# Stick-breaking attention: the weight exponentials of the last turn move from behind the logarithms of the new scores to ahead of them

## The chip, the cores and the metric

One core of one Trainium2 chip runs the whole program in one launch. The metric is the device time in microseconds; lower is better. The engines are called as the profile calls them: PE is TensorE, ACT is ScalarE, DVE is VectorE, POOL is GpSimd, SP issues the DMAs. Each engine takes its instructions strictly in the order in which the program lists them, and waits at semaphores.

## The reference, cut to what matters

Two layers are applied to 1024 prompt rows and 32 sample rows of width 1024, all in float32. Layer 0 is a differential attention, layer 1 a stick-breaking attention; each is followed by a gated mixing step. The change lies in layer 1 alone:

```python
z = jnp.einsum('bqhd,bkhd->bhqk', qb, kf) * (B_DH ** -0.5)
valid = k_pos[None, :] < qpb[:, None]
log_keep = jnp.where(valid, jax.nn.log_sigmoid(-z), 0.0)
after = lax.cumsum(log_keep, axis=3, reverse=True) - log_keep
a = jnp.where(valid, jnp.exp(jax.nn.log_sigmoid(z) + after), 0.0)
return jnp.einsum('bhqk,bkhd->bqhd', a, vf)
```

There are 16 heads of 64. The prompt has no past, the sample 512 past keys. `log_sigmoid(-z)` is minus a softplus, which the kernel takes as max(z, log(1 + exp(min(z, 40)))).

## The kernel before, in words

The program runs phase by phase: norm, layer 0 (`la_` in the profile), mix, norm, layer 1 (`stick_layer`, `lb_`), mix. Float32 products on PE are made of three matmuls of split operands (a high part, and a low part that is the rest), so DVE makes a cast and a subtraction for each operand that is split.

`stick_layer` walks over 8 groups of two heads; a hardware loop covers the first seven, the eighth is written out apart. Within a group work goes in 14 turns, i = 0 to 13 (`for i in range(NP + 1)`, one such loop for each engine). Turn i starts pair i of `PAIRS`, which is a block of 128 keys against a stretch of queries, for both heads: pairs 0 to 3 are keys 0 to 3 for the first 512 queries (512, 384, 256 and 128 queries wide), pair 4 is key block 0 for the second 512, pair 5 the sample (both heads in one instruction, 320 wide), pairs 6 to 8 key blocks 1 to 3 (512 wide), pairs 9 to 12 key blocks 4 to 7 (512, 384, 256 and 128). Pairs 0 to 3 and 9 to 12 are on the diagonal and have a mask product more on DVE (L1269).

The order of each engine in turn i is written out by hand:

- PE: the scores of pair i (L1471; it waits for `lb_a` of pair i - 2, whose PSUM bank it takes over), the values of pair i - 2 (L1529), then for pair i - 1 the prefix sums on top of the scores for head 0 and head 1 (`after`, L1493; each waits for that head's low half), the column sums (L1504), and last dense projection work (L103): in turns 0 to 2 tiles of this group, in turns 3 to 5 the gate, in turns 6 to 13 tiles of the next group (half a tile in 6, 7, 12 and 13, a whole one in 8 to 11). The eighth group has nothing to project in turns 6 to 13.
- DVE: the two clamps (L1250, from PSUM; each waits for the scores), the sum of an older pair (L1320), then for head 0 softplus (L1263, waits for the logarithm), cast (L1300) and low half (L1302), and the same for head 1. Behind these come gate pieces and the split of weights (L1229, L1234), and the low half of turned tiles (L1239). In the eighth group it splits the weights of the next stage instead (L1366).
- ACT: the two exponentials of the clamped scores (L1090), the two logarithms (L1095), in turns 4 to 6 an exponential and a logarithm of the gate (L1125, L1127), then the two weight exponentials of pair i - 1 (`weights`, L1105, PSUM to `lb_a`, which wait for `after` of that pair), the `keep` exponential (L1114), and behind them copies of weights, tiles and gates.
- POOL: the scaling of the output by `keep` (L1401), once per turn where there is one, and the gate product (L1406).
- SP: loads of weights and stores, which wait for what DVE and ACT have split or copied.

Exponential and logarithm come from one table set, loaded once ahead of the layer.

Of the kernel before, what the change touches and what calls it, by code (L numbers as in the profile page):

```python
# [106 lines left out]
def out_weights(h, part, k):  # L107

    return h[part][:, :, :].rearrange("p k n -> p (k n)")[:, k * D:(k + 1) * D]
# [777 lines left out]
def stick_layer(nc, top, name, h, w_in, k_past, v_past, k_out, v_out, o_dram, w_out, ident, masks, stage):  # L887
# [6 lines left out]
    NP, N, SPLIT = len(PAIRS), len(UNITS), len(UNITS) - 1  # L894
# [12 lines left out]
    units = lambda i: [s for s, x in enumerate(UNITS) if x[0:2] == PAIRS[i]]  # L907
# [7 lines left out]
    def span(c, b):  # L915

        q = max(0, b * P - c * QC)
        return q, QC - q, b >= 4 * c

    diagonal = sum(c < 2 and b >= 4 * c for c, b, _ in UNITS)  # L920
    with ExitStack() as ctx:
# [138 lines left out]
        @block.scalar  # L1060
        def _(act):
            act.preload_act_table_set("natural_log_exp_and_others")
            act.wait_ge(S["fill"], 1 + 1)

            def split_w(g, k):
                act.wait_ge(S[f"w_loaded{k % STAGES}"], Count(table, g).nth(f"w_loaded{k % STAGES}", 16 * (k // STAGES + 1)))
                act.activation(w[0][:, k, :], raw_w(k), ACT.Copy).then_inc(S["w_high"], 1)

            def split_gate(g, half_):
                act.wait_ge(S["gw_loaded"], Count(table, g).nth("gw_loaded", 16 * (half_ + 1)))  # L1070
                act.activation(wg[0][:, 4 * half_:4 * half_ + 4, :], raw_gate, ACT.Copy).then_inc(S["gw_high"], 1)

            def tokens(at, t):

                n = TILES[t][1]
                act.wait_ge(S["pj_tok"], at.nth("pj_tok", t + 1))
                act.activation(tok[0:n, t, 0:P], pj[0:n, t % 2, 0:P], ACT.Copy, scale=DH ** -0.5)
                act.activation(tok[0:n, t, P:], pj[0:n, t % 2, P:NQ], ACT.Copy).then_inc(S["tok_ready"], 1)

            def turned_high(at, t):  # L1080
                act.wait_ge(S["turned"], at.nth("turned", t + 1))
                act.activation(qk[0][:, :, tile_cols(t)], turned_bank(t), ACT.Copy).then_inc(S["turned_high"], 1)

            def body(r, more):
                at, ahead = Count(table, r), Count(table, r + 1)

                def exp(s):
                    x = views(s)[1]
                    act.wait_ge(S["clamped"], at.next("clamped"))
                    act.activation(x, x, ACT.Exp).then_inc(S["exp"], 1)  # L1090

                def log(s):
                    x = views(s)[1]
                    act.wait_ge(S["exp"], at.next("exp"))
                    act.activation(x, x, ACT.Ln, bias=1.0).then_inc(S["log"], 1)  # L1095

                def weights(s):
                    slot, _, _, a = views(s)
                    act.wait_ge(S["after"], at.next("after"))

                    if s >= 4:
                        act.wait_ge(S["pv"], at.nth("pv", pair(s - 4) + 1))
                    else:
                        act.wait_ge(S["pv"], at.before("pv"))
                    act.activation(a, slot, ACT.Exp).then_inc(S["a"], 1)  # L1105

                def keep(i):
                    n, q = carried(i), span(*PAIRS[i])[0]
                    act.wait_ge(S["sums"], at.next("sums"))
                    if n > 2:  # L1110
                        act.wait_ge(S["scaled"], at.nth("scaled", n - 2))
                    else:
                        act.wait_ge(S["scaled"], at.before("scaled"))
                    act.activation(kept[n % 2][:, q:], pj[:, 2, q:], ACT.Exp).then_inc(S["keep"], 1)  # L1114

                def gate_raw(c):
                    act.wait_ge(S["g_ready"], at.next("g_ready"))

                    act.wait_ge(S["o_ready"], at.before("o_ready"))
                    act.activation(gate[:, gate_cols(c)], gate_bank(c), ACT.Copy).then_inc(S["g_raw"], 1)  # L1120

                def gate_log(c):
                    g = gtmp[:, c % 2, :]
                    act.wait_ge(S["g_clamped"], at.next("g_clamped"))
                    act.activation(g, g, ACT.Exp, scale=-1.0).then_inc(S["g_exp"], 1)  # L1125
                    act.wait_ge(S["g_exp"], at.next("g_exp"))
                    act.activation(g, g, ACT.Ln, bias=1.0).then_inc(S["g_log"], 1)  # L1127

                def gate_sigmoid(c):
                    g = gtmp[:, c % 2, :]  # L1130
                    act.wait_ge(S["g_soft"], at.next("g_soft"))
                    act.activation(g, g, ACT.Exp, scale=-1.0).then_inc(S["g_sig"], 1)

                def next_tokens(t):

                    act.wait_ge(S["pv"], at.nth("pv", values_of(t)))
                    act.wait_ge(S["tok_stored"], at.all("tok_stored"))
                    tokens(ahead, t)

                for i in range(NP + 1):  # L1140
                    if i < NP:
                        for s in units(i):
                            exp(s)
                        for s in units(i):
                            log(s)
                    if i - 1 in GATE_AT:
                        gate_log(GATE_AT[i - 1])
                    if i >= 1:
                        for s in units(i - 1):
                            weights(s)  # L1150
                        if PAIRS[i - 1][1] > 0:
                            keep(i - 1)
                    if i - 1 in GATE_AT:
                        gate_sigmoid(GATE_AT[i - 1])
                    if more and i in WEIGHTS_AT:
                        if i == 3:
                            act.wait_ge(S["pj_tok"], at.all("pj_tok"))
                        for k in WEIGHTS_AT[i]:
                            split_w(r + 1, k)
                    if more and i in GATE_WEIGHTS_AT:  # L1160
                        act.wait_ge(S["g_ready"], at.all("g_ready"))
                        split_gate(r + 1, GATE_WEIGHTS_AT[i])
                    if not more and i in OUT_AT:
                        k = OUT_AT[i]
                        act.wait_ge(S["g_ready"], at.all("g_ready"))
                        act.wait_ge(S[f"out_loaded{k}"], 16 + 1)
                        act.activation(out_weights(h, 0, k), out_raw(k), ACT.Copy).then_inc(S["out_high"], 1)
                    if i == 0:
                        turned_high(at, 5)
                        act.wait_ge(S["pv"], at.before("pv"))  # L1170
                        tokens(at, 6)
                    if i == 1:
                        turned_high(at, 6)
                        tokens(at, 7)
                        act.wait_ge(S["past_turned"], at.all("past_turned"))
                        act.activation(kpt[0][:, :], pj[:, 2, :], ACT.Copy).then_inc(S["past_high"], 1)
                    if i == 2:
                        turned_high(at, 7)
                        tokens(at, 8)
                    if i == 3:  # L1180
                        turned_high(at, 8)
                    if i in GATE_AT:
                        gate_raw(GATE_AT[i])
                    if more:
                        if i == 7:
                            next_tokens(0)
                        if 8 <= i <= 11:
                            t = TILE_AT[i]
                            turned_high(ahead, t - 1)
                            next_tokens(t)  # L1190
                        if i == 12:
                            turned_high(ahead, 4)
                        if i == 13:
                            next_tokens(5)

            for k in range(KT):
                split_w(0, k)
            for half_ in range(2):
                split_gate(0, half_)
            for t in range(AHEAD):  # L1200
                tokens(Count(table, 0), t)
                if t > 0:
                    turned_high(Count(table, 0), t - 1)
            groups(act, body)

        @block.vector
# [826 lines left out]
```

## Time and profile before

| | before |
|---|---|
| median of 3 runs | 2196.36 us (2194.26 to 2197.1) |
| the profiled execution's own time | 2200.13 us |
| its span, first to last instruction | 2198.3 us |
| busy over the span: PE, DVE, ACT, POOL | 1943.0, 1234.1, 1001.0, 198.9 us |
| stretch of layer 1 | 1123 to 1912 us of the span |
| mean granted clock of PE | 0.941 of full speed |

The groups of layer 1 follow each other every 98.4 to 98.7 us, and their rows repeat, shifted by that much. The rows below are from the first group (1125 to 1224 us) where a time is given, unless their heading says otherwise. A row of the timeline gives the start in us, the duration, the engine, the line, the operation, out<-in with shapes, how many like instructions were merged into it, and in brackets the idle time of the engine just before it and what ended that. Durations of merged instructions are from the first start to the last end.

### The profile page before, as it was taken

The numbers are of one execution on the slowest core, as the hardware profiler recorded it, in microseconds if no ns is written. First come the engines' busy times: TensorE is split into PE (matmuls) and PEld (weight loads), VectorE is DVE, ScalarE is ACT, GpSimd is POOL, SyncE is SP. The second block draws the span as 40 slices with busy tenths as digits, with TensorE's granted clock in tenths as the row PEclk, the third lists the DMA queues.
The fourth block names the chain that finished last, engine by engine and source line by source line (L and its number), as shares of the span: only waits on it lengthen the run. The fifth ranks groups of instructions, "written<-read, shape, count | busy, mean of one in ns | idle before, by whom it ended". The sixth has DMA issues, their size and how long they took to land. (4 is left out here: it accounts for less than half of the span.)

```text
span 2198.3 us, 34267 instructions
## 1 busy us (share of the span) xinstructions
PE 1943.0 (88%) x10820; PEld 1567.1 (71%) x10820; DVE 1234.1 (56%) x2491; ACT 1001.0 (46%) x2248; POOL 198.9 (9%) x420
## 2 busy tenths in 40 slices
PE   2999999999999499994589999999999999589995
PEld 2878878878778378872477877777787877378873
DVE  4456455455564443332448687777868676743332
ACT  4445454454454432222436455564646555433322
POOL 0111111111111000000001010111101010100000
PEclk7999999999999799997599999999999999699997
DMA  3121112111112242111310101110110101251110
GB/s 126 49 60 50 45 44 64 47 44 53 58 34 64 85 152 71 62 37 51 117 31 24 58 19 60 41 49 29 53 54 23 58 19 45 75 172 62 62 37 22
DMA packets 129570, 126.78 MB, mean 58 GB/s; under 512 B 11888, under 2 KB 113840, under 8 KB 129520
## 3 DMA queue, kind: packets, MB, share of 16 engines
q1 hardware_dynamic: 127120, 117.50, 17.5%
q10 hardware_dynamic: 2400, 8.65, 1.0%
q8 instruction: 26, 0.43, 0.1%
q14 instruction: 24, 0.20, 0.0%
HBM read 91.52 MB, written 34.60 MB: 57 GB/s over the span
## 5 line engine op out<-in xcount | busy, mean ns | idle before, releaser
L103 PE MATMUL lb_pj<-lb_w_high,h_high 128*128 128x384 f32 (+1 forms) x576 | 203.5, 353 | 23.3 <-DVE lb_w_low L1229 13.2
L103 PE MATMUL la_pj<-la_w_high,h_high 128*128 128x384 f32 (+1 forms) x576 | 208.5, 362 | 12.2 <-DVE la_w_low L550 12.2
L103 PE MATMUL la_pj<-la_w_low,h_high 128*128 128x384 f32 (+1 forms) x576 | 196.3, 341 | 0.0
L103 PE MATMUL lb_pj<-lb_w_low,h_high 128*128 128x384 f32 (+1 forms) x576 | 195.6, 340 | 0.0
L103 PE MATMUL lb_pj<-lb_w_high,h_low 128*128 128x384 f32 (+1 forms) x576 | 195.5, 339 | 0.0
L103 PE MATMUL la_pj<-la_w_high,h_low 128*128 128x384 f32 (+1 forms) x576 | 195.4, 339 | 0.0
L1401 POOL TENSOR_TENSOR lb_o<-lb_o,lb_keep 128x512 f32<-128x512 f32 (+3 forms) x80 | 77.3, 967 | 948.2 <-ACT lb_keep L1114 948.2
L1090 ACT ACTIVATE lb_m<-lb_m 128x512 f32<-128x512 f32 (+4 forms) x200 | 98.8, 521 | 137.5 <-DVE lb_m L1250 136.8
L1263 DVE TENSOR_TENSOR lb_s<-lb_sc,lb_m 128x512 f32<-128x512 f32 (+4 forms) x200 | 110.2, 551 | 48.0 <-ACT lb_m L1095 47.9
L403 ACT ACTIVATE la_p<-la_sc,la_nm 128x128 f32<-128x128 f32 (+5 forms) x144 | 106.0, 738 | 58.0 <-DVE la_nm L584 56.1
L103 PEld LDWEIGHTS lb_pj<-lb_w_high,h_high 128*128 128x128 f32 (+1 forms) x576 | 104.5, 181 | 33.8 <-issue 14.3
L1250 DVE TENSOR_SCALAR lb_m<-lb_sc 128x512 f32<-128x512 f32 (+4 forms) x200 | 101.4, 547 | 44.8 <-PE lb_sc L1471 44.1
L103 PEld LDWEIGHTS la_pj<-la_w_high,h_high 128*128 128x128 f32 (+1 forms) x576 | 105.6, 183 | 18.0 <-issue 11.6
L1302 DVE TENSOR_TENSOR lb_s_low<-lb_s,lb_s_high 128x512 fp32r<-128x512 f32 (+1 forms) x192 | 107.4, 559 | 6.6
L582 DVE TENSOR_REDUCE la_mx<-la_sc 128x1 f32<-128x128 f32 (+5 forms) x144 | 107.7, 748 | 3.3 <-DVE la_sc L577 0.3
L103 PEld LDWEIGHTS lb_pj<-lb_w_high,h_low 128*128 128x128 f32 (+1 forms) x576 | 104.9, 182 | 5.1
L103 PEld LDWEIGHTS la_pj<-la_w_low,h_high 128*128 128x128 f32 (+1 forms) x576 | 104.7, 182 | 4.3
L103 PEld LDWEIGHTS la_pj<-la_w_high,h_low 128*128 128x128 f32 (+1 forms) x576 | 105.3, 183 | 3.2
L103 PEld LDWEIGHTS lb_pj<-lb_w_low,h_high 128*128 128x128 f32 (+1 forms) x576 | 104.2, 181 | 4.2
L1095 ACT ACTIVATE lb_m<-lb_m 128x512 f32<-128x512 f32 (+4 forms) x200 | 92.4, 507 | 0.3
L1300 DVE CAST lb_s_high<-lb_s 128x512 fp32r<-128x512 f32 (+1 forms) x192 | 77.6, 404 | 25.1
L1105 ACT ACTIVATE lb_a<-lb_sc 128x512 f32<-128x512 f32 (+4 forms) x200 | 87.1, 477 | 8.8 <-PE lb_sc L1493 7.9
(285 smaller groups left out, 4844.9 us busy)
## 6 DMA issues: line engine op xcount, KB each, us to landing
stage_a<-in_a_w_in SPq DMA_DIRECT2D x60, 192.0 KB, 3.3
stage_b<-in_b_w_in SPq DMA_DIRECT2D x60, 192.0 KB, 2.5
norm_a_xt<-in_x SPq DMA_DIRECT2D x8, 512.0 KB, 3.3
stage_a<-in_a_w_in SPq DMA_DIRECT2D x16, 256.0 KB, 3.8
out_ak<-la_tok SPq DMA_DIRECT2D x8, 512.0 KB, 3.3
out_av<-la_tok SPq DMA_DIRECT2D x8, 512.0 KB, 4.0
o_t<-la_o SPq DMA_DIRECT2D x16, 256.0 KB, 2.9
stage_a<-in_a_w_out SPq DMA_DIRECT2D x8, 512.0 KB, 4.5
```

The lines of the kernel that those rows point to most:

```text
L103: last = pe.matmul(out, x, y, start=start and n == 0, stop=stop and n == 2, **kw)
L403: act.activation(p[c][u % (3 - c)][0:n, 0:nk], scores_of(u)[:, c, :], ACT.Exp, bias=nm[0:n, u % 2, c:c + 1], accum_out=sums[0:n, u % 2, c: ...
L582: dve.reduce_max(mx[0:n, u % 2, c:c + 1], x[:, c, :], AX.X).then_inc(S["dve_link"], 1)
L1090: act.activation(x, x, ACT.Exp).then_inc(S["exp"], 1)
L1095: act.activation(x, x, ACT.Ln, bias=1.0).then_inc(S["log"], 1)
L1105: act.activation(a, slot, ACT.Exp).then_inc(S["a"], 1)
L1250: dve.tensor_scalar(x, slot, SOFT_MAX, None, ALU.min).then_inc(S["clamped"], 1)
L1263: ins = dve.tensor_tensor(sp, slot, x, ALU.max)
L1300: dve.tensor_copy(high, sp).then_inc(S["high"], 1)
L1302: dve.tensor_tensor(low, sp, high.bitcast(F32), ALU.subtract).then_inc(S["low"], 1)
L1401: pool.tensor_tensor(out, out, kept[n % 2][:, q:], ALU.mult).then_inc(S["scaled"], 1)
```

## The change

ScalarE's list of layer 1 is put in another order: in a turn it takes the two weight exponentials of the last pair between the two exponentials and the two logarithms of the new one. Semaphores, waits, buffers and the other engines' lists are as before. In turn 0 there are no weights, and in turn 13 no new scores, so that only turns 1 to 12 differ. In turns 4 to 6 the gate's exponential and logarithm come behind the weights now.

```diff
@@ -1141,13 +1141,15 @@
                     if i < NP:
                         for s in units(i):
                             exp(s)
+                    if i >= 1:
+                        for s in units(i - 1):
+                            weights(s)
+                    if i < NP:
                         for s in units(i):
                             log(s)
                     if i - 1 in GATE_AT:
                         gate_log(GATE_AT[i - 1])
                     if i >= 1:
-                        for s in units(i - 1):
-                            weights(s)
                         if PAIRS[i - 1][1] > 0:
                             keep(i - 1)
```

## Rows read from the trace of the kernel before

**Rows 1.** Busy time by stretch: length, then each engine's busy us (instructions), PEclk, DMA.

```profile
1421.00:1519.00 98.00, 94.53 (x593) 75.95 (x591) 74.89 (x160) 54.58 (x135) 12.48 (x13) 1.00 0.14 43
1812.00:1912.00 100.00, 83.23 (x456) 59.56 (x455) 75.55 (x153) 53.45 (x119) 13.08 (x14) 0.85 0.19 59
...
1860.00:1870.00 10.00, 6.50 (x35) 4.36 (x34) 7.50 (x13) 5.47 (x12) 0.94 (x1) 0.66 0.02 6
```

**Rows 2.** PE's waits (total, times, longest): fourth group, two rows; eighth group, one.

```profile
PE lb_sc L1471 <- ACT lb_a L1105: 2.2, 3, 1.4
PE lb_sc L1493 <- DVE lb_s_low L1302: 1.3, 2, 1.0
...
PE lb_sc L1471 <- ACT lb_a L1105: 13.3, 6, 2.8
```

**Rows 3.** All of layer 1: DVE's waits.

```profile
DVE lb_s L1263 <- ACT lb_m L1095: 47.9, 81, 1.3
```

**Rows 4.** Timeline of ACT: turn 4's weights, then turn 7.

```profile
1156.79 0.42 ACT L1105 ACTIVATE lb_a<-lb_sc 128x128 f32<-128x128 f32 x2
...
1177.23 1.14 ACT L1095 ACTIVATE lb_m<-lb_m 128x512 f32<-128x512 f32 x2
1178.27 1.06 ACT L1105 ACTIVATE lb_a<-lb_sc 128x512 f32<-128x512 f32 x2
1179.22 0.60 ACT L1114 ACTIVATE lb_keep<-lb_pj 128x512 f32<-128x512 f32 x1
```

**Rows 5.** Timeline of DVE, turns 3 and 6 to 10.

```profile
1145.62 0.49 DVE L1250 TENSOR_SCALAR lb_m<-lb_sc 128x128 f32<-128x128 f32 x2 [1.43 <-PE lb_sc L1471]
...
1174.33 0.69 DVE L1302 TENSOR_TENSOR lb_s_low<-lb_s,lb_s_high 128x512 fp32r<-128x512 f32 x1
...
1175.38 1.28 DVE L1250 TENSOR_SCALAR lb_m<-lb_sc 128x512 f32<-128x512 f32 x2
1176.57 0.98 DVE L1327 TENSOR_TENSOR lb_o<-lb_o,lb_gate 128x512 f32<-128x512 f32 x1
...
1177.88 0.69 DVE L1263 TENSOR_TENSOR lb_s<-lb_sc,lb_m 128x512 f32<-128x512 f32 x1 [0.22 <-ACT lb_m L1095]
...
1180.59 0.95 DVE L1300 CAST lb_s_high<-lb_s 128x512 fp32r<-128x512 f32 x1
...
1182.19 1.28 DVE L1250 TENSOR_SCALAR lb_m<-lb_sc 128x512 f32<-128x512 f32 x2
...
1195.38 0.67 DVE L1269 TENSOR_TENSOR lb_s<-lb_s,strict 128x128 f32<-128x128 f32 x1
...
1196.65 0.69 DVE L1302 TENSOR_TENSOR lb_s_low<-lb_s,lb_s_high 128x512 fp32r<-128x512 f32 x1
...
1202.68 0.95 DVE L1269 TENSOR_TENSOR lb_s<-lb_s,strict 128x128 f32<-128x128 f32 x1
...
1204.17 0.56 DVE L1302 TENSOR_TENSOR lb_s_low<-lb_s,lb_s_high 128x384 fp32r<-128x384 f32 x1
```

**Rows 6.** Timeline of PE: prefix sums of head 1 for pairs 6, 7, 9 and 10.

```profile
1175.12 0.47 PE L1493 MATMUL lb_sc<-lb_s_high,lb_tri 128*128 128x512 f32 x1
...
1182.32 0.50 PE L1493 MATMUL lb_sc<-lb_s_high,lb_tri 128*128 128x512 f32 x1 [0.30 <-DVE lb_s_low L1302]
...
1199.13 0.44 PE L1493 MATMUL lb_sc<-lb_s_high,lb_tri 128*128 128x512 f32 x1
...
1207.26 0.39 PE L1493 MATMUL lb_sc<-lb_s_high,lb_tri 128*128 128x384 f32 x1
```

**Rows 7.** Timeline of POOL, turns 6 and 7.

```profile
1176.07 0.94 POOL L1406 TENSOR_TENSOR lb_gate<-lb_gate,lb_gtmp 128x352 f32<-128x352 f32 x1 [8.21 <-ACT lb_gtmp L1132]
1179.98 1.28 POOL L1401 TENSOR_TENSOR lb_o<-lb_o,lb_keep 128x512 f32<-128x512 f32 x1 [2.97 <-ACT lb_keep L1114]
```

**Rows 8.** Timeline, eighth group: DVE in turn 6, PE in turn 7.

```profile
1857.64 1.29 DVE L1250 TENSOR_SCALAR lb_m<-lb_sc 128x512 f32<-128x512 f32 x2 [2.50 <-PE lb_sc L1471]
...
1861.93 0.69 PE L1471 MATMUL lb_sc<-lb_qk_high 64*128 64x512 f32 x2 [1.90 <-ACT lb_a L1105]
```

## The prediction

> **What bounds the kernel now.** I read four views, in this order. First the busy times by group of the second attention: each of the first seven head groups takes 98 to 99 us and TensorE is busy in 94.5 of 98, VectorE in 74.9, ScalarE in 54.6; the eighth takes 100 us with TensorE at 83 [rows 1]. TensorE alone seems to be the bound. Second the waits, which show where it isn't: in a steady group TensorE waits 2.2 us for the weight exponentials (`lb_a`, the line that the change moves) and 1.3 us for the low half of VectorE's split; in the eighth group it waits 13.3 us for `lb_a` [rows 2]. Third, VectorE's largest single wait in the layer is for the logarithm: 47.9 us in 81 waits [rows 3]. Fourth the order of time in turns 6 to 10 of the first group, which decides: VectorE starts the clamps of turn 7 and of turn 8 with no idle time in front of them [rows 5], although their scores were finished before; its only gaps there are for the logarithm. In these turns VectorE is the bound and TensorE's waits are its shadow. Its order per turn is two clamps, the sum of an older turn, then softplus, cast and low half for head 0 and again for head 1, and softplus of head 0 needs the logarithm of head 0.
>
> So one path runs: clamp, two exponentials, logarithm, softplus, split, next clamp, all in one turn. The weight exponentials lie off it: they are behind both logarithms, in a stretch where VectorE has 3.8 us of softplus and split to do anyway.
>
> **The change, part by part.** Nothing is added or removed: the same ScalarE instructions are issued, with the same waits. The two weight exponentials of the last turn go from behind the two logarithms (and, in turns 4 to 6, behind the gate's two) to between exponentials and logarithms. No DMA is issued by ScalarE and SP's queue is not passed. There are two direct effects.
>
> Given: `lb_a` of the last turn is there earlier by one pair of logarithms, 1178.27 - 1177.23 = 1.04 us at 512 wide [rows 4]. TensorE's scores of the next turn need it, as they reuse the bank. That can take away at most the 2.2 us per steady group.
>
> Taken: the logarithm starts later by the pair of weights, 1179.22 - 1178.27 = 0.95 us at 512 wide; by 0.3 behind a 128 wide pair (0.42 for both, and the next one starts before the end) [rows 4]; for the sample's single 320 wide instruction 0.40 is my estimate, somewhat under half the 512 wide pair. This goes straight into VectorE's wait, since that ends on the logarithm. Where the weights themselves must wait for TensorE's sums of the last turn, the logarithm now queues behind that wait too, and so do the gate's exponentials and the `keep` for POOL; in turns 4 to 11 of a steady group those sums are done before the exponentials end, so I count nothing for it there.
>
> Turns 0 to 3: turn 0 has no weights to move. Turns 1 to 3 are delayed by up to 1 us, but VectorE idles 1.43 us ahead of turn 3's clamps for scores [rows 5], and again ahead of turn 4's; I take nothing. Turns 12 and 13 are alike.
>
> Turns 4 to 11, VectorE's lateness as a running sum. Turn 4: 0.3. Turn 5: 0.3 + 0.95 = 1.25. Turn 6: + 0.40 = 1.65. Turns 7 to 10: 0.95 each from the order alone. To that comes a second term in turns 7 to 10, from POOL. A VectorE instruction that meets a running POOL one stretches until POOL is through: the product of `lb_o` and the gate took 0.98 us, where a two-input instruction of its width takes 0.69 (the low half in turn 9), and ended at 1177.55, 0.54 after POOL's end at 1177.01; the cast of head 1 in turn 7 took 0.95 instead of 0.43, ending 0.28 after POOL's at 1181.26 [rows 5, 7]. In both, the end is POOL's end plus the instruction's own time less 0.15. Softplus of head 1, which reads PSUM and stands just ahead of that cast, ran beside the same POOL instruction and wasn't stretched. POOL starts on `keep`, whose place in the turn doesn't move (1179.98 - 1175.38 = 4.60 us behind the clamp), while softplus of head 0 moves from 1177.88 - 1175.38 = 2.50 to 3.45 behind it, the cast to 4.27 and the low half to 4.73. Then POOL's 1.28 us, begun at 4.65 during the cast, fall on the low half of head 0, not on the softplus of head 1: it would end at 4.65 + 1.28 + 0.54 = 6.47 instead of 5.42, a loss of 1.05 where the cast lost 0.52. So + 0.53 in turn 7, and the same in turn 8. In the diagonal turns POOL now stretches the mask product of head 1, which takes 0.29 alone: 0.67 in turn 9 and 0.95 in turn 10 [rows 5], losses of 0.38 and 0.66; placed likewise they become about 1.1 (+ 0.75) and 0.86 (+ 0.2). The bounds of this term: 0 if the low half isn't stretched (the trace shows none that met POOL), - 1.0 per group if POOL then meets nothing in turns 7 and 8, and the 2.0 of this sum; I take the 2.0, because the gate product is the nearest row: the same operation with two SBUF inputs.
>
> The Trainium skill's page "SBUF — State Buffer", section "Who interferes with whom", says that a VectorE instruction with two SBUF inputs contends with a GpSimd one that reads SBUF and that the second to issue blocks fully until the first ends. By it the low half does stretch; the 0.98 us product agrees. By it the sum is that with the POOL term, without it that of the lower bound.
>
> Running sum: turn 7 1.65 + 0.95 + 0.53 = 3.1; turn 8 4.6; turn 9 4.6 + 0.95 + 0.75 = 6.3; turn 10 7.45.
>
> What TensorE makes of it: it must have the low half of head 1 before it adds that head's prefix sums, and everything else, the next group's projections too, queues behind. Turn 6: low half ends 1175.02, matmul 1175.12, no slack: TensorE 1.6 late. Turn 7: the matmul at 1182.32 waits 0.30 for the low half already: 3.1 late. Turn 9: ends 1197.34, matmul 1199.13, slack 1.8: 6.3 - 1.8 = 4.5. Turn 8 has about turn 9's slack (a whole projection lies ahead of the matmul in both): 4.6 - 1.8 is under 3.1, nothing new. Turn 10: ends 1204.73, matmul 1207.26, slack 2.5: 7.45 - 2.5 = 4.95 [rows 5, 6]. Behind turn 10 VectorE recovers its lateness in idle time, TensorE, full, doesn't. So 5 us per steady group, the 2.2 us given included (TensorE would now wait for the low half in these places). Without the POOL term the same steps give 1.6, 2.6, 2.7 and 2.9: 3 us.
>
> The eighth group has no projections, and weights to load for the next stage on VectorE instead. In turns 4 and 5 the delay is hidden: the clamp of turn 6 waits 2.50 us for scores [rows 8]. From turn 6 on VectorE is full: 0.95 in each of turns 6 to 10 (in turn 6 with a wait for the sample's sums), some 0.7 and 0.5 in turns 11 and 12: 6.0; the POOL term, by the same steps in its turns 7 to 11, is 2.7. Together 8.7, and what follows it, the layer's last store, starts that much later.
>
> Sum: 7 x 5 + 9 = 44 us; with POOL at nothing 7 x 3 + 6 = 27. Against the profiled execution's own 2200.1 us (span 2198.3) that is 2244; the median of the runs is 3.8 lower, so I forecast 2240 us, and 2223 at the lower bound.
>
> **The rivals.** (a) The weights are what TensorE waits for, and to have them 1.04 us earlier takes those waits away: 7 x 2.2 + 13.3 = 28.7 us, so 2168 if all goes [rows 2]. It decides if scores, not VectorE, come last ahead of a clamp. For it: the waits are there, under this very name. Against: the clamps of turns 7 and 8 start without idle time [rows 5]. 0.06, and then probably not all.
>
> (b) The delay is absorbed: VectorE idles 23 us of a 98 us group. Then 2196, within 4. It would need slack at the low halves; turns 6 and 7 have none [rows 5, 6]. 0.05.
>
> (c) The POOL term is nothing or a gain: 2223, down to 2216 with the gain in all groups. For it: no stretched low half in the trace. 0.14.
>
> (d) TensorE's clock. In steady groups it is at full speed; in the eighth group's 1860 to 1870 us the granted clock was 0.66, between its two levels of 1.2 and 2.4 GHz, from the first matmul behind an idle time of 1.90 us that followed dense work (0.69 us for the 0.50 of the steady groups' scores) [rows 1, 8]. With the change a steady group has TensorE idle about 5 of the 14 us between 1171 and 1185, in pieces of 0.7 to 1.2 (ahead of turn 7's scores, then for four low halves). If the clock falls there, the projections behind run at half speed for a while: 0.66 over 10 us is 6.8 us at half speed, which would cost 3.4 us of dense work; 3 us x 7 = 21, so 2261. Against: the steady groups' present waits, 3.5 us in five pieces [rows 2], keep full speed. The Trainium skill, "TensorE: Matmul & The Clock Gate", section "What's actually happening", has the slow state as the default and activity as what releases it; the row agrees. 0.25.
>
> **How the numbers follow.** Forecast 0.50, with 2230 to 2252 as its own range; (a) 0.06, (b) 0.05, (c) 0.14, (d) 0.25. A change of under 0.2%, some 4 us, can't be told from none here. The range runs from 2214, below (c), to 2270, which takes in a (d) half as dear again. Slower: forecast, (c), (d) and a sliver of (b), 0.90; same 0.04; faster 0.06.
>
> **What would show it.** VectorE's wait for the logarithm in the layer rises from 47.9 to above 110 us; TensorE's wait for `lb_a` in a steady group falls from 2.2 to near nothing while its wait for the low half rises from 1.3 to 5 or more; a steady group is 103 to 104 us long; some low halves are about 1.7 us instead of 0.69, which would prove the POOL term. All stages ahead of 1125 us are unchanged. I am wrong if groups stay at 98.7 (rival b), or if VectorE now waits for scores ahead of clamps 7 to 10 (rival a); a granted clock under 1.00 in the first seven groups is rival (d).

## The result and the profile after

The changed kernel takes 2241.35 us (median of 4 runs, 2239.92 to 2243.52) against 2196.73 (4 runs, 2194.26 to 2200.07) for the kernel before: 1.0203 times as long, with a 95% interval of 1.0185 to 1.0221. The profiled execution has a span of 2238.6 us against 2198.3.

I measure a head group from one copy of the past keys' high part (`kpt_high`, once per group) to the next, and the eighth from there to the last store of `o_t`. Before, the groups are 98.7 us long, seven times, and 85.39; after, 103.6, seven times, and 94.11. That is +4.9 in each steady group and +8.72 in the eighth, +43.0 in layer 1. The span grew by 2.7 less, since layer 1 began 3.0 us earlier in this execution (its first exponential at 1122.34 us, not 1125.34); the stages ahead don't differ in the code. To compare rows of the first group, 3.0 us are therefore to be added to a time of after. Lines behind the edit are numbered 2 higher (L1263 is L1265 now); in the experiments they shift by a few more.

Busy time by stretch, the changed kernel (length, each engine's busy us and instructions, granted clock, DMA), which answers [rows 1], and two stretches of 5 us out of the fourth group. The 98 us were a whole group before, and are 5.6 us less than one now:

```profile
1421.00:1519.00 98.00, 93.53 (x566) 73.51 (x565) 73.31 (x152) 51.17 (x127) 11.72 (x12) 0.97 0.15 43
...
1480.00:1485.00 5.00, 3.45 (x29) 2.14 (x30) 4.16 (x8) 2.04 (x5) 0.00 (x0) 0.76 0.34 103
1485.00:1490.00 5.00, 5.00 (x17) 4.51 (x16) 3.65 (x7) 4.06 (x8) 1.62 (x2) 0.56 0.17 58
```

All engines are a little less busy in 98 us, TensorE too. And the granted clock, 1.00 in a steady group before, is 0.97: a share of 0.76 and 0.56 over 5 us each is (0.24 + 0.44) x 2 x 5 = 6.8 us of this group at the lower of the two levels. Groups 1, 3, 4 and 7 have such a fall of 6.8 us, groups 2, 5 and 6 one of 3.4 to 3.5, and all seven are 103.6 us long.

The waits of the changed kernel (total, times, longest): VectorE's over the span, answering [rows 3], and TensorE's in the fourth group (two rows), in the second (one) and in the eighth (two), answering [rows 2]:

```profile
DVE lb_s L1265 <- ACT lb_m L1095: 125.7, 104, 2.0
...
PE lb_sc L1495 <- DVE lb_s_low L1304: 3.8, 5, 1.0
PE lb_sc L1473 <- ACT lb_a L1105: 1.0, 1, 1.0
...
PE lb_sc L1495 <- DVE lb_s_low L1304: 5.1, 6, 1.2
...
PE lb_sc L1473 <- ACT lb_a L1105: 8.1, 6, 3.0
PE lb_sc L1495 <- DVE lb_s_low L1304: 7.6, 12, 1.2
```

The wait for the logarithm went from 47.9 to 125.7 us. TensorE waits less for the weights (2.2 to 1.0 in a steady group, 13.3 to 8.1 in the eighth) and more for the low half (1.3 to 3.8 in the fourth group, to 5.1 in the second; 1.0 to 7.6 in the eighth).

ScalarE in turn 7 of the first group, changed kernel, as in [rows 4]; the weights now stand between exponentials and logarithms:

```profile
1174.58 1.23 ACT L1090 ACTIVATE lb_m<-lb_m 128x512 f32<-128x512 f32 x2
1175.72 1.06 ACT L1105 ACTIVATE lb_a<-lb_sc 128x512 f32<-128x512 f32 x2
1176.67 1.15 ACT L1095 ACTIVATE lb_m<-lb_m 128x512 f32<-128x512 f32 x2
1177.71 0.59 ACT L1114 ACTIVATE lb_keep<-lb_pj 128x512 f32<-128x512 f32 x1
```

VectorE and POOL in turns 7 to 10 of the same group, answering [rows 5, 7]:

```profile
1173.87 1.28 DVE L1252 TENSOR_SCALAR lb_m<-lb_sc 128x512 f32<-128x512 f32 x2
...
1177.33 0.69 DVE L1265 TENSOR_TENSOR lb_s<-lb_sc,lb_m 128x512 f32<-128x512 f32 x1 [1.18 <-ACT lb_m L1095]
1178.15 0.43 DVE L1302 CAST lb_s_high<-lb_s 128x512 fp32r<-128x512 f32 x1
1178.62 1.67 DVE L1304 TENSOR_TENSOR lb_s_low<-lb_s,lb_s_high 128x512 fp32r<-128x512 f32 x1
...
1181.49 0.69 DVE L1304 TENSOR_TENSOR lb_s_low<-lb_s,lb_s_high 128x512 fp32r<-128x512 f32 x1
1182.09 1.28 DVE L1252 TENSOR_SCALAR lb_m<-lb_sc 128x512 f32<-128x512 f32 x2
...
1186.85 1.68 DVE L1304 TENSOR_TENSOR lb_s_low<-lb_s,lb_s_high 128x512 fp32r<-128x512 f32 x1
...
1191.28 1.28 DVE L1252 TENSOR_SCALAR lb_m<-lb_sc 128x512 f32<-128x512 f32 x2
...
1195.89 1.55 DVE L1302 CAST lb_s_high<-lb_s 128x512 fp32r<-128x512 f32 x1
...
1201.24 1.01 DVE L1252 TENSOR_SCALAR lb_m<-lb_sc 128x384 f32<-128x384 f32 x2
...
1205.64 1.52 DVE L1304 TENSOR_TENSOR lb_s_low<-lb_s,lb_s_high 128x384 fp32r<-128x384 f32 x1
```

```profile
1178.46 1.28 POOL L1403 TENSOR_TENSOR lb_o<-lb_o,lb_keep 128x512 f32<-128x512 f32 x1 [2.96 <-ACT lb_keep L1114]
```

Three things are to be seen. VectorE still starts the clamps of turns 7 to 10 without idle time, so it is still the bound there; its gap ahead of softplus has grown from 0.22 to 1.18. The low half of head 0 in turns 7 and 8 takes 1.67 instead of 0.69: POOL, which began at 1178.46, ran until 1179.74, and the low half ends at 1180.29, 0.55 behind it. And the clamps, with 3.0 added, come later than before by 1.49, 2.90, 4.34 and 6.05 us in turns 7, 8, 9 and 10.

### The profile page after: what moved, and what is told of

Read it like the earlier page. It is cut to its first block and busy times, and to the rows that moved or that the text cites. A ratio compares the mean times of both kernels' runs of the same rounds, so it can differ in the third digit from the quotient of the medians.

```text
span 2238.6 us, 34267 instructions
## 1 busy us (share of the span) xinstructions
PE 1967.3 (88%) x10820; PEld 1581.2 (71%) x10820; DVE 1252.0 (56%) x2491; ACT 997.0 (45%) x2248; POOL 200.7 (9%) x420
## 5 line engine op out<-in xcount | busy, mean ns | idle before, releaser
L1090 ACT ACTIVATE lb_m<-lb_m 128x512 f32<-128x512 f32 (+4 forms) x200 | 98.7, 521 | 205.4 <-DVE lb_m L1252 204.7
L1265 DVE TENSOR_TENSOR lb_s<-lb_sc,lb_m 128x512 f32<-128x512 f32 (+4 forms) x200 | 110.2, 551 | 125.7 <-ACT lb_m L1095 125.7
L1304 DVE TENSOR_TENSOR lb_s_low<-lb_s,lb_s_high 128x512 fp32r<-128x512 f32 (+1 forms) x192 | 129.9, 676 | 6.6
L1495 PE MATMUL lb_sc<-lb_s_high,lb_tri 128*128 128x512 f32 (+1 forms) x192 | 82.3, 429 | 40.0 <-DVE lb_s_low L1304 39.9
L1302 DVE CAST lb_s_high<-lb_s 128x512 fp32r<-128x512 f32 (+1 forms) x192 | 98.8, 514 | 25.1
```

The lines of the kernel that those rows point to most:

```text
L1265: ins = dve.tensor_tensor(sp, slot, x, ALU.max)
L1302: dve.tensor_copy(high, sp).then_inc(S["high"], 1)
L1304: dve.tensor_tensor(low, sp, high.bitcast(F32), ALU.subtract).then_inc(S["low"], 1)
L1495: last = pe.matmul(slot, tri[:, :], part, **add)
```

## The experiments

**The change in halves: turns 7 to 12 alone, turns 1 to 6 alone.** The early place holds only for `i >= 7`, or only for `i < 7`; elsewhere the weights stay where they were.

```diff
-                    if i >= 1:
+                    if i >= 1 and i >= 7:      # second run: i < 7
                         for s in units(i - 1):
                             weights(s)
...
                     if i >= 1:
+                        if not (i >= 7):       # second run: not (i < 7)
+                            for s in units(i - 1):
+                                weights(s)
                         if PAIRS[i - 1][1] > 0:
                             keep(i - 1)
```

> The order of the change in turns 7 to 12 alone; turns 1 to 6 as before. Theory (the logarithm's delay and POOL's stretch, each turn for itself): VectorE is 0.95 + 0.53 = 1.5 us late after turn 7, 3.0 after turn 8, 4.65 after turn 9, 5.8 after turn 10; less the slack of the low halves (1.8 and 2.5 us in turns 9 and 10) that makes TensorE 3.3 us late per steady group, 7 x 3.3, and 7.7 in the eighth: 31 us over before. Rival 'the gate's pieces in turns 4 to 6 carry it': under 10 us over before. Rival 'a = nothing but the clock': no clear share for either half.

> The other half: the order of the change in turns 1 to 6 alone, turns 7 to 12 as before. Theory: VectorE is 1.65 us late after turn 6 and stays so, TensorE 1.6 per steady group, 1 us in the eighth: 12 us over before, and with the other half's 31 the 43 to 45 of the whole. Rival 'the gate's pieces carry it': 30 us or more over before.

Measured: turns 7 to 12 alone 2228.2 us, 1.0143 (1.0118 to 1.0168), groups 102.11, eighth 93.23, so +3.41 and +7.84. Turns 1 to 6 alone 2212.49 us, 1.0074 (1.0046 to 1.0102), eighth 86.32 (+0.93), but steady groups that alternate: 101.46, 100.36, 101.29, 100.22 and so on, +1.5 to +1.7 in every second and +2.5 to +2.8 in the others. The later turns are as expected. Of the early ones the short groups are as expected; the long ones were a surprise. They are the ones in which the granted clock fell for 6.7 to 6.9 us; in the short ones it fell for 3.5 us (the second) or not at all. Busy time by stretch, the kernel with turns 1 to 6 alone, turn 7 of a long group (two rows) and of the short one behind it (one):

```profile
1370.00:1375.00 5.00, 2.88 (x28) 1.64 (x28) 3.98 (x8) 2.72 (x6) 0.00 (x0) 0.84 0.22 67
1375.00:1380.00 5.00, 4.73 (x13) 4.15 (x14) 4.61 (x10) 4.21 (x8) 0.94 (x1) 0.50 0.29 94
...
1475.00:1480.00 5.00, 3.85 (x20) 3.17 (x18) 4.62 (x9) 2.94 (x6) 0.95 (x1) 1.00 0.35 105
```

**Keeping the clock up there.** Thirty matmuls of 128 columns, whose results nobody reads, fill TensorE's three idle places in turn 7 of the first seven groups.

```diff
+                    if more and i == 7:
+                        pe.wait_ge(S["g_raw"], at.all("g_raw"))
+                        busy(10)                # ten matmuls into unused columns of a PSUM bank
                     if i < NP:
                         scores(i)
...
                         for s in units(i - 1):
+                            if more and i == 7:
+                                busy(10)
                             after(s)
```

> The kernel with only the turns below 7 changed, with the same thirty added matmuls in turn 7 of the first seven groups. There the groups alternated between 101.3 us (with a granted clock of 0.84 and 0.50 in two stretches of 5 us) and 100.2 (1.00 throughout). My theory (the 1.1 us are the price of the clock): all groups 100.2 to 100.5 at a granted clock of 1.00, total 2208. Rival (the alternation has another cause, the clock only goes with it): groups still alternate by 1 us though the clock is at 1.00, total 2212.

Measured: 2208.01 us, 1.0045 (1.003 to 1.0061), all seven groups 100.2. The third group has a clock of 1.00 now (busy time by stretch, this kernel):

```profile
1334.00:1434.00 100.00, 98.20 (x626) 80.03 (x624) 75.69 (x160) 54.37 (x135) 12.59 (x13) 1.00 0.14 42
```

So the longer fall of the clock cost 1.1 us in each long group, and the early turns themselves cost 11.7 us, the 12 expected. With the later turns' 32.3 that is 44.0, the whole change.

**The same in the changed kernel**, first with that edit and nothing else, then with the ten ahead of turn 7's scores and eight within each prefix sum of turns 7 to 10, which add zeros to the scores.

```diff
-                    def after(s):
+                    def after(s, extra=0):         # 8 in turns 7 to 10 of the first seven groups
...
+                        for _ in range(extra):
+                            pe.matmul(slot[0:DH, 0:P], half[:, 1, 0:DH], tri[:, :], **add)
                         pe.wait_ge(S["low"], at.nth("low", split_before(s) + 1))
```

> The changed kernel, with ten added matmuls of 128 columns into unused PSUM columns (the results are not read) at each of three places of turn 7 of the first seven groups where TensorE waits 0.7 to 0.95 us: ahead of the scores, and ahead of head 0's and of head 1's prefix sums. Both theories: the granted clock of these groups goes from 0.97 back to about 1.00. My theory (VectorE sets the turns 7 to 10, the half-speed matmuls of the changed kernel only fill time in which TensorE would have waited for a low half): groups stay at 103.6 within 0.4, TensorE's wait for the low half in a group rises from 3.8 to 4.5 or more, total 2241 within 4. Rival (d), the clock has a price in the changed kernel: 6.7 us at half speed per group are 3.3 us, groups 100.3 to 102.5, total 2218 to 2234.

> The changed kernel with added matmuls whose result changes nothing (128 columns each): ten ahead of turn 7's scores and eight ahead of each head's prefix sums in turns 7 to 10 of the first seven groups, so that TensorE doesn't fall idle there while it waits for a low half. The run with thirty of them in turn 7 alone moved the drop of the granted clock one turn on and halved it (3.4 us at half speed a group instead of 6.8), and the group stayed at 103.6. My theory (VectorE sets these turns): the clock of these groups is 1.00 and they stay at 103.6 within 0.3, total 2241 to 2245. Rival (d), a half-speed stretch costs: groups 100.3 to 102.5, total 2218 to 2234.

Measured: 2244.33 us, 1.0213 (1.0197 to 1.0229), with groups of 103.6, where the fall came one turn later and lasted 3.4 us in four groups and did not come in groups 2, 5 and 7; then 2239.9 us, 1.020 (1.018 to 1.0221), with groups of 103.6. The fourth group of the second kernel, busy time and then TensorE's wait:

```profile
1443.00:1546.70 103.70, 100.90 (x671) 81.86 (x671) 77.78 (x161) 54.02 (x137) 12.75 (x13) 1.00 0.14 41
```

```profile
PE lb_sc L1497 <- DVE lb_s_low L1304: 2.8, 5, 1.0
```

The clock is 1.00 in the whole group and the group is not shorter. Here the half-speed matmuls cost nothing: they fill time in which TensorE would have waited for VectorE. The Trainium skill, "TensorE: Matmul & The Clock Gate", section "What's actually happening", says that activity is what releases the throttle; these two traces agree, 0.97 without the added matmuls and 1.00 with them. The low-half wait rose to the expected 4.5 only in the groups of the first kernel that had no fall; it was 3.4 to 3.6 in its others and 2.8 in the second kernel, where the added matmuls stand in part of that time themselves.

**POOL's share.** In the changed kernel and in the one before, the scaling works on one column only; the rest of it is left out, and its waits stand.

```diff
-  pool.tensor_tensor(out, out, kept[n % 2][:, q:], ALU.mult)
+  pool.tensor_tensor(out[:, 0:1], out[:, 0:1], kept[n % 2][:, q:q + 1], ALU.mult)
```

> The changed kernel with POOL's scaling cut to one column (the rest of the scaling is left out; its waits stand), so that POOL holds nothing for long. Theory: the stretched low halves and casts of turns 7 to 10 (0.98, 0.99, 1.12 and 0.96 us) go, the logarithm's delay stays: VectorE's largest low half is 0.70 us, the steady group is 2.1 us over that of before instead of 4.9, the eighth 3.6 instead of 8.7: about 18 us over before, 25 under the changed kernel. Rival 'order alone, POOL is nothing': within 5 us of the changed kernel. Rival 'TensorE's clock carries part of it': more than 5 us is left over even against the cut kernel of the old order plus 25.

> The kernel before with the same cut of POOL's scaling. Theory: its stretched instructions (0.52, 0.54, 0.38 and 0.66 us in turns 7 to 10) go, but then scores or lb_a are next: 0.3 to 1.0 us per steady group, 2.4 in the eighth, 5 to 10 us under before. The difference of the two cut kernels is the logarithm's delay alone: 7 x 3 + 6 = 27 us, bounds 22 to 30. Rival 'POOL is nothing': no change from before, and the two cut kernels differ by 43.

Measured: changed kernel with the short scaling 2218.12 us, 1.0101 (1.0074 to 1.0128), groups 100.6 to 101.8, eighth 89.11. Kernel before with it 2193.02 us, 0.9993 (0.9977 to 1.0009), groups 98.97, eighth 83.08. The eighth group is as expected in both (+3.7, -2.3), and the difference of the two kernels with the short scaling is 25 us where 27 was expected. The steady groups of the changed kernel are +1.9 to +3.1 where 2.1 was expected: the two with a fall of the clock of 3.4 us take 100.7, the five with one of 6.8 us 101.3 to 101.8. The steady groups of the kernel before did not gain: +0.27 instead of -0.3 to -1.0. Their clock was at the lower level for 3.4 us in every group, which it was not before. In other kernels here, groups with a fall of that length were longer by nothing to 0.7 us, so what these would be at full clock stays open.

**All of POOL's work, at another time.** In the changed kernel the scaling of turns 7 to 12 waits for the low half of head 1, so that it runs beside the next turn's clamps.

```diff
                     if PAIRS[i - 1][1] > 0:
+                        if 7 <= i < NP:
+                            pool.wait_ge(S["low"], at.nth("low", split_before(units(i)[1]) + 1))
                         scale(i - 1)
```

> The changed kernel, all work done, where GpSimd's scaling of the output waits in turns 7 to 12 for the low half of head 1 of that turn, so that its 1.28 us fall on the next turn's clamps, the sum and the wait for the logarithm. My theory (the price of the scaling is which VectorE instruction it meets; clamps, which read PSUM, aren't stretched; VectorE's sum, which needs the scaled output, has the wait for the logarithm of 1.18 us behind it as slack): low halves at 0.69, steady groups 101.3 to 102 as with the scaling cut to one column, eighth group 89 to 90, total 2216 to 2224. Rival 1 (clamps and sums are stretched as well): no gain, 2241. Rival 2 (the sum waits for the scaling on the path): groups 102.5 to 103.3, total 2230 to 2239.

Measured: 2216.33 us, 1.0092 (1.0071 to 1.0112), groups 100.63, a little better than expected, eighth 89.09. Timeline of this kernel, VectorE in turns 7 and 8 of the first group, and POOL:

```profile
1176.88 0.69 DVE L1304 TENSOR_TENSOR lb_s_low<-lb_s,lb_s_high 128x512 fp32r<-128x512 f32 x1
...
1179.38 1.28 DVE L1252 TENSOR_SCALAR lb_m<-lb_sc 128x512 f32<-128x512 f32 x2
1181.03 0.69 DVE L1322 TENSOR_TENSOR lb_o<-lb_acc,lb_o 128x512 f32<-128x512 f32 x1 [0.37 <-POOL lb_o L1403]
1182.85 0.69 DVE L1265 TENSOR_TENSOR lb_s<-lb_sc,lb_m 128x512 f32<-128x512 f32 x1 [1.13 <-ACT lb_m L1095]
```

```profile
1179.69 1.30 POOL L1403 TENSOR_TENSOR lb_o<-lb_o,lb_keep 128x512 f32<-128x512 f32 x1 [5.94 <-DVE lb_s_low L1304]
```

The low half takes 0.69 again, and the clamps, which read PSUM, take the same 1.28 with POOL beside them. The sum waits 0.37 for the scaled output, and that is taken out of the wait for the logarithm behind it. So 25 us of the changed kernel's time hang on which VectorE instruction POOL meets, and not on POOL's work. They are not all of the change's making, as POOL stretched VectorE before it too: with the short scaling the change still costs 25 us, which leaves some 19 of the 44 to what it does to POOL.

**The weights earlier without a later softplus.** The kernel before, with the two weights between the logarithm of head 0 and that of head 1; in turns 4 to 6 they thereby come ahead of the gate's exponential and logarithm too.

```diff
-                        for s in units(i):
-                            log(s)
...
+                    if new:                        # new = units(i) if i < NP else []
+                        log(new[0])
                     if i >= 1:
                         for s in units(i - 1):
                             weights(s)
+                    for s in new[1:]:
+                        log(s)
+                    if i - 1 in GATE_AT:
+                        gate_log(GATE_AT[i - 1])
```

> The kernel before, with the two weight exponentials between the logarithm of head 0 and that of head 1. Softplus of head 0 then starts when it did; the logarithm of head 1 comes 0.95 us later, at about 1179.3, still ahead of the 1179.8 at which VectorE is through with head 0; the weights come 0.5 us earlier. My theory (what costs is the delay of head 0's softplus, not the move of the weights): VectorE's wait for the logarithm stays at about 48 us, low-half waits stay, groups within 0.3 of 98.7, eighth group 0 to 1 shorter, total 2194 to 2197. Rival (a), the waits for the weights set the time: half of them go, 7 x 1.1 + 6.6 = 14 us, total 2182.

Measured: 2200.0 us, 1.0014 (1.0005 to 1.0024), groups 98.9 (two of them 99.25 to 99.28, with a fall of the clock of 3.5 us), eighth 85.36. TensorE's waits in the fourth group, and VectorE's for the logarithm over the span:

```profile
PE lb_sc L1496 <- DVE lb_s_low L1305: 2.9, 3, 1.2
PE lb_sc L1474 <- ACT lb_a L1105: 0.5, 1, 0.5
...
DVE lb_s L1266 <- ACT lb_m L1095: 47.9, 81, 1.3
```

This is the plainest answer to rival (a). The wait for the weights fell from 2.2 to 0.5 us, and the wait for the low half rose from 1.3 to 2.9: together 3.4 instead of 3.5. What was taken away in one place was waited for in the next, as VectorE had not become faster. I had expected at most 2 us less and got 3 to 4 more; where the 0.2 us per group come from stays open.

**The other way round: an earlier softplus.** The kernel before, with exponential and logarithm of head 0, then those of head 1.

```diff
                         for s in units(i):
                             exp(s)
-                        for s in units(i):
                             log(s)
```

> The kernel before, with exponential and logarithm of head 0 ahead of exponential and logarithm of head 1. Logarithm of head 0 ends up to 0.5 us earlier, less what the wait for its own exponential costs; that of head 1 ends where it did or 0.2 later, with 0.5 us of slack. VectorE's wait for the logarithm falls from 47.9 to about 25 us. If VectorE's lateness sets the steady groups in this direction too: 0.3 us in each of turns 6 to 10, groups 97.2 to 98.2, eighth 84, total 2185 to 2192 (my forecast 2189). Rival: TensorE, busy in 94.5 of 98 us, is the bound as soon as VectorE is earlier (as the run with the shortened scaling suggests, which did not shorten the steady groups): groups 98.7, eighth 84, total 2195.

Measured: 2190.31 us, 0.9971 (0.9959 to 0.9983), five groups 97.7 and two 98.4 (the two with a fall of the clock, of 3.4 us), eighth 85.79. The wait for the logarithm is 21.0 us. So VectorE's lateness sets the steady group in this direction too, by 1.0 us. The eighth group missed its 84: POOL's scaling now lies almost wholly on the split of head 1, and takes the gain back there. Timeline, VectorE in turn 7 of the eighth group, this kernel and then the kernel before; in the first group it is the low half of head 1 in turn 8 that takes 1.67 (third row):

```profile
1861.07 1.54 DVE L1299 CAST lb_s_high<-lb_s 128x512 fp32r<-128x512 f32 x1
...
1872.31 0.87 DVE L1300 CAST lb_s_high<-lb_s 128x512 fp32r<-128x512 f32 x1
...
1182.29 1.67 DVE L1301 TENSOR_TENSOR lb_s_low<-lb_s,lb_s_high 128x512 fp32r<-128x512 f32 x1
```

Two versions built on it followed: the weights of turns 4 to 6 ahead of the gate's exponential and logarithm, and the same with POOL's scaling put behind the low half of head 1 as above.

```diff
+                    if i >= 1:
+                        for s in units(i - 1):
+                            weights(s)
                     if i - 1 in GATE_AT:
                         gate_log(GATE_AT[i - 1])
                     if i >= 1:
-                        for s in units(i - 1):
-                            weights(s)
```

> The kernel with exponential and logarithm head by head, with the weight exponentials of turns 4 to 6 ahead of the gate's exponential and logarithm instead of behind. The sample's weights come 0.9 us earlier, and TensorE's wait of 1.64 us ahead of turn 7's scores falls to about 0.7. My theory: VectorE starts the clamps of turn 7 without idle time already, so the wait is its shadow; what goes is the drop of the clock in two groups of seven (0.75 us each) and 0 to 0.3 in each group: groups 97.4 to 97.7, total 2186 to 2189. Rival: TensorE's idle time is the bound there, 0.9 us in each group: groups 96.8, total 2182.

> The same with GpSimd's scaling of turns 7 to 12 behind the low half of head 1, as in the changed kernel's run above. VectorE is freed of stretches of 0.5, 1.0, 1.0 and 0.9 us, and waits 0.2 to 0.3 for the scaled output ahead of each sum instead. My forecast: eighth group 2 us shorter, 83.8; steady groups 0 to 0.5 shorter, as TensorE is busy in 95.2 of 98 us there; total 2183 (2180 to 2187). Rival: the sum's wait for the scaling costs what the stretch cost, total as without it.

Measured: 2190.5 us, 0.9969 (0.9957 to 0.9981), all groups 97.9, eighth 85.82, so nothing was gained; the long groups went, the short ones grew by 0.2. TensorE's wait ahead of turn 7's scores fell from 1.64 to 0.94, and the one ahead of turn 8's grew from 0.16 to 0.78: a shadow again. With POOL moved 2184.24 us, 0.994 (0.9924 to 0.9957), groups 97.33, eighth 81.90. Timeline of that kernel, VectorE in turns 7 and 8, first group:

```profile
1177.90 0.68 DVE L1263 TENSOR_TENSOR lb_s<-lb_sc,lb_m 128x512 f32<-128x512 f32 x1
...
1183.33 0.69 DVE L1320 TENSOR_TENSOR lb_o<-lb_acc,lb_o 128x512 f32<-128x512 f32 x1 [0.38 <-POOL lb_o L1401]
1183.93 0.68 DVE L1263 TENSOR_TENSOR lb_s<-lb_sc,lb_m 128x512 f32<-128x512 f32 x1
```

No softplus of head 0 waits for its logarithm in these turns any more. This version is 13 us faster than the kernel before and 57 us faster than the changed one.

## Why the prediction was right, and where it was not

The forecast of 2240 us holds, and the step that carried it, reading VectorE and not TensorE as the bound of turns 7 to 10, is shown from three sides: the logarithm later costs (the change), the weights earlier bring nothing (weights between the logarithms), the logarithm earlier brings something (head by head).

- **The order term and the lateness.** Forecast as a running sum 1.65, 3.1, 4.6 and 6.3 us at the ends of turns 6 to 9; the clamps behind them were 1.49, 2.90, 4.34 and 6.05 late. TensorE's prefix sums of head 1 for pairs 6, 7, 9 and 10, forecast 1.6, 3.1, 4.5 and 4.95 late, came 1.45, 2.91, 4.31 and 4.83 late. Steady group 5.0 forecast, 4.9 measured; eighth 8.7 and 8.72. The 100 us that I gave the eighth group were the length of the window; the group itself takes 85.4 us, and no term used that figure.
- **POOL.** The low halves of turns 7 and 8 took the forecast 1.7 us, 0.98 more than alone. The Trainium skill, "SBUF — State Buffer", section "Who interferes with whom", says that a VectorE instruction with two SBUF inputs contends with a GpSimd one that reads SBUF; these rows agree. In turns 9 and 10 I named the wrong victim: not the mask product of head 1 but the cast of head 0 (1.55 us) and the low half of head 0 (1.52). The losses, 1.55 - 0.43 = 1.12 and 1.52 - 0.56 = 0.96, came near the 1.1 and 0.86 put on the mask product, but against what POOL cost before (0.38 and 0.66) the result is the same sum by another row.
- **The division of the sum.** In the eighth group the runs with the short scaling give 89.11 - 83.08 = 6.0 for the order and 2.7 for POOL, the forecast's two numbers. In the steady group they give 2.3 on average (1.7 with the moved scaling, 100.63 - 98.97) for the order and the rest of 4.9 for POOL, where I had put 3 and 2. Both kernels with the short scaling had falls of the clock, so this division is not settled, and that the two parts add up to the 4.9 measured is in part luck.
- **TensorE's waits: the terms that missed.** Weights forecast near nothing, measured 1.0; low-half wait forecast 5 or more, measured 3.8 in the fourth group. The first is the wait ahead of turn 7's scores, 1.42 before and 0.95 after, which is for the sample's weights of turn 6. They moved ahead of the logarithms and of the gate's two instructions, but stand behind exponentials of clamps that are themselves late, and so they came only 1172.46 - (1168.68 + 3.0) = 0.78 us earlier. The second is the clock. In the groups with 6.8 us at the lower level the low-half wait is 3.8 to 4.2, in those with 3.4 to 3.5 us it is 5.1 to 5.4, as forecast, and the group is 103.6 in both. In the fourth group all waits rose by 4.8 - 3.5 = 1.3, and 6.8 us at half speed lengthen dense matmuls by some 3.4; together 4.7 of the group's 4.9. Timeline of TensorE, changed kernel, turn 7 (two rows), turn 8 (one), turn 10 and turn 11:

```profile
1173.57 0.80 PE L1495 MATMUL lb_sc<-lb_s_high,lb_tri 128*128 128x512 f32 x1 [0.90 <-DVE lb_s_low L1304]
1174.16 0.63 PE L1495 MATMUL lb_sc<-lb_s_low,lb_tri 128*128 128x512 f32 x1
...
1182.23 0.50 PE L1495 MATMUL lb_sc<-lb_s_high,lb_tri 128*128 128x512 f32 x1
...
1200.44 0.50 PE L1495 MATMUL lb_sc<-lb_s_high,lb_tri 128*128 128x512 f32 x1 [0.96 <-DVE lb_s_low L1304]
...
1209.09 0.45 PE L1495 MATMUL lb_sc<-lb_s_high,lb_tri 128*128 128x384 f32 x1 [0.31 <-DVE lb_s_low L1304]
```

  The third row is the prefix sum of pair 7's head 1, which the forecast had waiting. It starts without idle time at 1182.23, although its low half was ready no earlier than 1181.49 + 0.69 = 1182.18: the slow matmuls had used the wait up. The last two rows, the prefix sums of pairs 9 and 10, do wait, and set how late the group ends.
- **Rival (d).** Its sign came, a granted clock of 0.97, and with it my argument against it fell (that the present waits keep full speed). Its price did not come in the seven steady groups of the changed kernel (shown by the two runs with added matmuls, and by the equal length of groups with a fall of 6.8 and of 3.4 us), but 1.1 us per fall came in the version with turns 1 to 6 alone. In the eighth group the granted clock is 0.82 before and 0.73 after; no run held it up there, so whether it has a share in the 8.72 stays open. A chance of 0.25 was not too much for the mechanism; what I had not seen is that slow matmuls first fill waits that TensorE has anyway.
- **Rivals (a) to (c).** (a) is refuted by the weights between the logarithms, (b) by the group length, (c) by the stretched low half and by 25 us that POOL's place is worth.

## What to carry to other kernels

A wait of the busiest engine can be the shadow of another engine's lateness: look whether that other engine starts its next piece without idle time, and if so, an edit that removes the wait by delaying that engine loses. Count the delay as a running sum over the turns, let it out only at measured slack, and ask at each step which instruction a second engine's transfer or port use will now meet, since here some 19 of the 44 us came from that. When the critical engine waits for a result in two halves, chain the work so that the first half is ready first.

## What the runs showed of the hardware

- The stretch of a VectorE instruction follows one rule in all rows looked at, within 0.03 us: it ends at POOL's end plus its own time less 0.15. The low half of turn 7: 1179.74 + 0.69 - 0.15 = 1180.28, measured 1180.29. A clamp with POOL beside it took the 1.28 it takes alone.
- The granted clock fell in turn 7 behind two idle pieces of 0.95 and 0.87 us within otherwise dense work, and stayed low for some 7 us. With one and the same list of instructions it fell fully (6.7 to 6.9 us) in groups 1, 3, 5 and 7, by half (3.5 us) in group 2 and not in 4 and 6 (turns 1 to 6 alone). A full fall cost 1.1 us there and nothing in the changed kernel. Groups with a half one were longer by 0.14 us there, by 0.4 and 0.7 in the kernels with the weights between the logarithms and with head by head, and by nothing with POOL's scaling moved (three groups with a fall, all of 100.6); no run held the clock up in those three kernels.
